# Mixing products ahead of the shift, six weight slots, and mix weights laid out unit by unit

## The edit

PE does the products of mix units 0 to 3 before, between and behind the steps of the shift, and all four `row_part` calls of block 0 after them; `w_used`, which frees a mix slot, is raised only there for these four. Units 4 and 5 get slots of their own, in the place of two spare slots, which the modulation weights take over afterwards. DVE makes the mix sums two units ahead; `combine` and `update_x` stand at other units, and the last mix sums stand ahead of the last two vector products. Units 0 and 1 are loaded ahead of the last four and the last two units of the shift, and the first two FFN units after the last modulation weights. The first-row sums of the shift take two columns per group in place of 32 per tile, the row patch goes to even and odd sums (four products in place of two), and the weights of the mix are laid out by the host so that each unit is one 8 KB piece per partition.

```diff
-    between = [3, 2, 3, 3, 3, 2] + [2] * 6 + [3] * 3 + [LATE]
+    between = [1, 3, 3, 3, 3, 3] + [3, 3, 2, 3, 3, 2, 3, 2] + [0, LATE]
-    runs, mix_after = [], []
-    for i, w in enumerate(mix_units):
+    runs, mix_after = [], [len(units) - 2 * SHIFT_LAST, len(units) - SHIFT_LAST]
+    for i in range(len(mix_units)):
         runs.append(others[:between[i]])
         others = others[between[i]:]
-        mix_after.append(len(units) - SHIFT_LAST * (i == 0))
-        units += [("up", 0), ("up", 1)] * (i == len(mix_units) - 1) + runs[-1]
+        if i + SUMS_LEAD < len(mix_units):
+            mix_after.append(len(units))
+        units += runs[-1]
+    units += [("up", 0), ("up", 1)]
...
-    COMBINE0 = 5
-    UPDATED = [7, 9, 13]
-    AHEAD = UPDATED[-1] + 1
+    COMBINED = [4, 8, 12]
+    UPDATED = [6, 9, 13]
+    SPARE_MIX = (MIX_SLOTS, MIX_SLOTS + 1)
...
-    mix_v = w_mix.rearrange("(k p) n -> p k n", p=P)
+    mix_v = w_mix.rearrange("(u p) (a n) -> u p a n", p=P, a=UK)
...
                 elif n < MIX_SLOTS:
                     sp.wait_ge(chan_sum, F_TILES)
+                elif n in SPARE_MIX:
+                    sp.wait_ge(modp_lo, DT)
+                    sp.wait_ge(nyquist_ready, 1)
                 else:
-                    sp.wait_ge(w_used, n - MIX_SLOTS + 1)
-                sp.dma_start(mixw[n % MIX_SLOTS][:, :, :],
-                             mix_v[:, UK * q:UK * (q + 1), COLS * d:COLS * (d + 1)])\
-                    .then_inc(mix_full[n % MIX_SLOTS], 16)
+                    before = max(m for m in range(n) if mix_slot(m) == mix_slot(n))
+                    sp.wait_ge(w_used, before + 1)
+                sp.dma_start(mixw[mix_slot(n)][:, :, :],
+                             mix_v[n])\
+                    .then_inc(mix_full[mix_slot(n)], 16)
...
+                for i, vector in enumerate((mods[:, SHIFT1, :], nyquist[:, :])):
+                    nc.vector.tensor_reduce(group_sums[:, i, :], vector.rearrange("p (g d) -> p g d", g=GROUPS),
+                                            mybir.AxisListType.X, ALU.add).then_inc(shift_ready, 1)
...
             mix_sums(0)
-            shift_vector()
+            mix_sums(1)
...
-            for n in range(MU):
-                if 1 <= n < AHEAD:
-                    mix_sums(n)
+            for n in range(MU - 1):
                 if n == 0:
-                    run_gemvs(0, 0, 2)
+                    run_gemvs(0)
+                    shift_vector()
+                if n + SUMS_LEAD < MU:
+                    mix_sums(n + SUMS_LEAD)
+                if n == 1:
+                    run_gemvs(1, 0, 2)
                     shift_token()
-                    run_gemvs(0, 2)
-                elif n < AHEAD:
+                    run_gemvs(1, 2)
+                elif n >= 2:
                     run_gemvs(n)
-                if n == AHEAD - 1:
-                    for later in range(AHEAD, MU - 1):
-                        mix_sums(later)
-                        run_gemvs(later)
-                if n == COMBINE0:
-                    combine(0)
+                if n in COMBINED:
+                    combine(COMBINED.index(n))
                 if n in UPDATED:
-                    y = UPDATED.index(n)
-                    if y >= 1:
-                        combine(y)
-                    if n == AHEAD - 1:
-                        mix_sums(MU - 1)
-                    update_x(y)
+                    update_x(UPDATED.index(n))
...
-                for k in range(DT):
-                    mm = nc.tensor.matmul(banks[0:FIRSTS, 4, 0:32], pick[:, GROUPS - 1 - k // GT:GROUPS - 1 - k // GT + FIRSTS], shift32[:, k, :],
-                                          start=(k == 0), stop=(k == DT - 1))
+                pe.wait_ge(shift_ready, 4)
+                for g in range(GROUPS):
+                    mm = nc.tensor.matmul(banks[0:FIRSTS, 4, 0:2], pick[:, GROUPS - 1 - g:GROUPS - 1 - g + FIRSTS],
+                                          group_sums[:, :, g], start=(g == 0), stop=(g == GROUPS - 1))
...
+            gemv_rows(SHIFT1, shift_tiles[0])
+            pe.wait_ge(f_done, 2 * F_TILES)
+            pe.wait_ge(f_zero, 1)
+            pe.wait_ge(w_lo, 1)
+            products(0)
+            gemv_rows(SHIFT1, shift_tiles[1])
+            pe.wait_ge(gemv_step, SCALE1_STEPS + SHIFT1_STEPS)
+            add_share(5, acc_a).then_inc(shift_added, 1)
+            pe.wait_ge(w_lo, 2)
+            products(1, (0,))
+            turn_rows(1, 7)
+            products(1, (1,))
+            transform_shift()
+            pe.wait_ge(w_lo, 3)
+            products(2)
+            turn_rows(2, 7, FT)
+            pe.wait_ge(w_lo, 4)
+            products(3)
+            pe.wait_ge(token_step, 10)
+            pe.wait_ge(w0_in, 48)
+            first_part(0)
+            for n in range(GROUPS):
+                row_part(n).then_inc(w_used, 1)
...
-        "g_final": a["g_final"].reshape(1, d), "w_mix": w_mix,
+        "g_final": a["g_final"].reshape(1, d), "w_mix": by_units(w_mix, 4, 512),
```

More of the change, by code:

```diff
@@ L56, in fourier_ffn_block @@
     SHARE = 4
+    SUMS_LEAD = 2
     SHIFT1, SCALE1, GATE1, SHIFT2, SCALE2, GATE2 = range(6)
@@ L124, in fourier_ffn_block, with mix_slot, mix_loads @@
     position = {w: u for u, w in enumerate(units)}
+    def mix_slot(n):
+        return n if n in SPARE_MIX else n % MIX_SLOTS
+    def mix_loads(n):
+        return 16 * sum(mix_slot(m) == mix_slot(n) for m in range(n + 1))
     def tables_before(w):
@@ L132, in step_at, with row_bank @@
         return p * PS + (U0 + i)
+    def row_bank(d):
+        return 4 * ((d + 1) % 2) if d else 7
     def used_before(i):
@@ L146, in taken_up @@
     def taken_up(u):
+        if not isinstance(u, int):
+            return first_after[u[1]]
         return len(units) + u if units[u][0] == "up" else u
-    holder = list(range(RAW)) + [None] * SPARE
+    first_after = {n: position[runs[n - SUMS_LEAD][-1]] for n in SPARE_MIX}
+    holder = list(range(RAW)) + [("mix", n) for n in SPARE_MIX] + [None] * (SPARE - len(SPARE_MIX))
     slot_at_unit, before_unit = list(range(RAW)), [None] * RAW
@@ L282, in fourier_ffn_block @@
         pick_r = place("pick_r", [P, PICK], F32R, region(PICK))
-        pair_of = small("pair_of", [P, 2])
+        pair_of = small("pair_of", [P, 4])
+        token_gap = small("token_gap", [P, F_TILES])
+        group_sums = small("group_sums", [P, 2, GROUPS])
         ssq_part = small("ssq_part", [P, TT, DB])
@@ L332, in fourier_ffn_block @@
         f_zero, pick_set = sem("f_zero"), sem("pick_set")
+        block_done = sem("block_done")
         pairs_set, row_sum, row_out, gate_sum = sem("pairs_set"), sem("row_sum"), sem("row_out"), sem("gate_sum")
         w0_in = sem("w0_in")
-        mix_full = [sem(f"mix_full{s}") for s in range(MIX_SLOTS)]
+        mix_full = [sem(f"mix_full{s}") for s in range(MIX_SLOTS + len(SPARE_MIX))]
         w_sum = sem("w_sum")
@@ L407, in consumed, with consumed_holder @@
                 return w_lo, MU + 2 * (w[1] + 1)
+            def consumed_holder(h):
+                return consumed(units[h]) if isinstance(h, int) else (w_used, h[1] + 1)
             def load(w, slot, chunk=0):
@@ L444, in _ @@
                 elif u >= RAW:
-                    sp.wait_ge(*consumed(units[before_unit[u]]))
+                    sp.wait_ge(*consumed_holder(before_unit[u]))
                 load(w, slot_at_unit[u])
@@ L454, in period @@
                     elif first:
-                        sp.wait_ge(*consumed(units[holder[ffn_slots[j]]]))
+                        sp.wait_ge(*consumed_holder(holder[ffn_slots[j]]))
                     else:
@@ L618, in even_copy @@
             def even_copy(d):
-                act.wait_ge(w_used, (DT // UK) * (d + 1))
+                act.wait_ge(block_done, d + 1)
                 if d >= 1:
@@ L626, in row_copy @@
             def row_copy(d):
-                act.wait_ge(row_sum, d + 1)
-                nc.scalar.activation(row_parts[:, :], banks[:, 4 * ((d + 1) % 2), 0:HALF], ACT.Copy).then_inc(row_out, 1)
+                if d == 0:
+                    act.wait_ge(w_used, GROUPS)
+                else:
+                    act.wait_ge(row_sum, d)
+                nc.scalar.activation(row_parts[:, :], banks[:, row_bank(d), 0:HALF], ACT.Copy).then_inc(row_out, 1)
             row_copy(0)
@@ L813, in _ @@
             dve.wait_ge(turned, 1)
-            nc.vector.tensor_tensor(pair_of[:, :], ident[:, 0:64:32], ident[:, 64:P:32], ALU.add).then_inc(pairs_set, 1)
+            nc.vector.tensor_tensor(pair_of[:, :], ident[:, 0:64:16], ident[:, 64:P:16], ALU.add).then_inc(pairs_set, 1)
             nc.vector.tensor_copy(c_t[:, :], banks[:, 1, 0:DT]).then_inc(vec_ready, 1)
@@ L996, in shift_token @@
                 nc.vector.tensor_tensor(two_first[:, 0:1], f0[:, 0:1], first[:, 0:1], ALU.add).then_inc(token_step, 1)
-                nc.vector.tensor_scalar(two_first[:, 1:2], first[:, 16:17], 0.5, None, ALU.mult).then_inc(token_step, 1)
```

(70 more changed lines are left out.)

20 lines of the change are left out of this document (10 added, 10 removed).

## The program it belongs to

```python
def _modulate(x, g, shift, scale):
    return _rmsnorm(x, g) * (1 + scale) + shift

def _sq_relu_mlp(h, w_in, w_out):
    return jnp.square(jax.nn.relu(h @ w_in)) @ w_out

def fourier_mix(h, w_out):
    b, n, d = h.shape
    hg = h.astype(jnp.float32).reshape(b, n, FNO_GROUPS, d // FNO_GROUPS)
    f = jnp.fft.fftn(hg, axes=(1, 3), norm='ortho').real
    return f.reshape(b, n, d).astype(h.dtype) @ w_out

# one layer; d 2048, 512 tokens, 4 groups, d_ff 8192
mod_x = (silu_c @ w_ada[i] + b_ada[i])[:, None, :]
sh1, sc1, ga1, sh2, sc2, ga2 = jnp.split(mod_x, N_ADA, axis=-1)
hx = _modulate(x, g_norm_mix[i], sh1, sc1)
ox = fourier_mix(hx, fno_w_out[j])
x = x + ga1 * ox
x = x + ga2 * _sq_relu_mlp(_modulate(x, g_norm_ffn[i], sh2, sc2), w_ffn_in[i], w_ffn_out[i])
return _rmsnorm(x, g_final)
```

## Baseline

| | |
|---|---|
| time, median of 3 | 1641.08 us (1639.21 to 1641.23) |
| profiled execution | 1637.52 us, its span 1635.7 us |
| PE, PEld, DVE, ACT busy | 97%, 75%, 78%, 34% of the span |
| HBM read, written | 263.71 MB, 8.39 MB |
| mix weight loads | 16 of 1024 KB, median 15.2 us from issue to landing |
| modulation weight loads into raw, into spare | 52 and 28 of 1024 KB, 8.5 and 12.7 us |

### Profiler output for the unedited kernel

The page is one execution under the profiler, slowest core; times in us unless marked ns, Lnnn a source line. Parts: engine busy times, 40 slices in busy tenths (PEclk is TensorE's granted clock), DMA queues, the critical chain, the costliest instruction groups (busy, mean ns, idle before and its releaser), DMA issues.

```text
span 1635.7 us, 18429 instructions
## 1 busy us (share of the span) xinstructions
PE 1581.6 (97%) x7025; PEld 1230.4 (75%) x7025; DVE 1270.5 (78%) x1182; ACT 549.3 (34%) x668; POOL 17.8 (1%) x32
## 2 busy tenths in 40 slices
PE   5999989999999999999999999999999999999997
PEld 4663333788888888888888888888888888888875
DVE  6758998868888888877777777777777777777878
ACT  5320112553333333333333333333333333333332
POOL 0000000100000000000000000000000000000000
PEclk9999999999999999999999999999999999999998
DMA  8999997724444444333333333333333333332352
GB/s 336 363 411 412 410 398 280 306 78 154 155 154 155 154 155 154 129 104 103 103 103 103 103 103 103 103 103 103 103 103 102 103 102 104 102 104 102 105 204 103
DMA packets 97035, 272.71 MB, mean 167 GB/s; under 512 B 4388, under 2 KB 5716, under 8 KB 85076
## 3 DMA queue, kind: packets, MB, share of 16 engines
q1 hardware_dynamic: 93664, 249.91, 42.5%
q0 software_dynamic: 3184, 22.14, 3.8%
q10 hardware_dynamic: 144, 0.07, 0.0%
HBM read 263.71 MB, written 8.39 MB: 166 GB/s over the span
## 4 chain that ended last, share of the span: by engine, by line
PE 82%; DVE 12%; DMA 2%; issue 2%; ACT 1%; SPq 0%; DVEq 0%; ACTq 0%
PE banks L1371 16%; PE banks L1372 16%; PE banks L1373 16%; PE banks L1708 11%; PE banks L1712 11%; PE banks L1710 11%; DVE acc_s L869 2%; DVE acc_a L869 2%; DVE acc_b L1070 1%; DVE mixw L967 1%; DMA raw<-in_w_ada 1%; DMA xres<-in_x 1%; DVE stp L1210 1%; PE banks L1389 1%; DMA raw<-in_w_ffn_out 1%
## 5 line engine op out<-in xcount | busy, mean ns | idle before, releaser
L1210 DVE TENSOR_TENSOR stp<-raw,stp 128x1024 fp32r<-128x1024 f32 x330 | 402.1, 1223 | 156.2 <-ACT stp L736 153.7
L736 ACT ACTIVATE stp<-raw 128x1024 fp32r<-128x1024 f32 x330 | 343.1, 1054 | 521.6 <-PE banks L1373 231.3
L1371 PE MATMUL banks<-acts,stp 128*128 128x512 f32 x1024 | 400.4, 391 | 0.2 <-DVE acts L1147 0.2
L1372 PE MATMUL banks<-acts,stp 128*128 128x512 f32 x1024 | 398.9, 390 | 0.0
L1373 PE MATMUL banks<-acts,stp 128*128 128x512 f32 x1024 | 398.9, 390 | 0.0
L1708 PE MATMUL banks<-stp,hid 128*128 128x512 f32 x840 | 326.9, 389 | 0.3 <-DVE stp L1210 0.3
L1712 PE MATMUL banks<-stp,hid 128*128 128x512 f32 x840 | 326.8, 389 | 0.0
L1710 PE MATMUL banks<-stp,hid 128*128 128x512 f32 x840 | 326.8, 389 | 0.0
L1231 DVE TENSOR_TENSOR dacc<-dacc,banks 128x1024 f32<-128x1024 f32 x202 | 245.6, 1216 | 14.3 <-PE banks L1712 14.3
L1371 PEld LDWEIGHTS banks<-acts,stp 128*128 128x128 f32 x1024 | 192.5, 188 | 40.5 <-DVE acts L1147 0.6
L1373 PEld LDWEIGHTS banks<-acts,stp 128*128 128x128 f32 x1024 | 192.5, 188 | 40.2
(11 more groups left out here) (203 smaller groups left out, 1243.0 us busy)
## 6 DMA issues: line engine op xcount, KB each, us to landing
raw<-in_w_ffn_in SPq DMA_DIRECT2D x64, 1024.0 KB, 7.3
raw<-in_w_ffn_out SPq DMA_DIRECT2D x64, 1024.0 KB, 5.1
raw<-in_w_ada SPq DMA_DIRECT2D x52, 1024.0 KB, 8.5
spare<-in_w_ada SPq DMA_DIRECT2D x28, 1024.0 KB, 12.7
mixw<-in_w_mix SPq DMA_DIRECT2D x16, 1024.0 KB, 15.2
gate_w<-in_w_ada POOLq DMA_DIRECT2D x16, 1024.0 KB, 5.3
xres<-in_x SPq DMA_DIRECT2D x4, 1024.0 KB, 11.7
xmix_d<-xres POOLq DMA_DIRECT2D x4, 1024.0 KB, 11.5
```

The lines of the kernel that those rows point to most:

```text
L736: nc.scalar.activation(stp[:, slot, 0, :, :], source.rearrange("p (a n) -> p a n", a=2), ACT.Copy).then_inc(w_hi, 1)
L1210: nc.vector.tensor_tensor(stp[:, slot, 1, :, :], source.rearrange("p (a n) -> p a n", a=2), stp[:, slot, 0, :, :].bitcast(F32), ALU.subtra ...
L1371: nc.tensor.matmul(bank, w_hi_ap, m_hi, start=first, stop=False)
L1372: nc.tensor.matmul(bank, w_hi_ap, m_lo, start=False, stop=False)
```

## A guess before measuring

Between 150 and 262 us DVE, the DMA engines and PE were taken as almost level limits, leaving only idle time to win: 6.3 + 2.4 - 2 = about 6.5 us, so 1634.5 us, between 1627 and 1644.

## Measured

Run time went up by 0.53%.

| | before | changed |
|---|---|---|
| median of 5 runs | 1639.21 us | 1647.43 us |
| ratio to before, 95% interval | 1 | 1.0053, [1.004, 1.0066] |
| span of the profiled execution | 1635.7 us | 1645.2 us |
| first FFN product on PE | 296.33 us | 306.55 us |
| from there to the end of the span | 1339.4 us | 1338.7 us |

The kernel became slower by 8.2 us by the medians (9.4 us in the two profiled executions), and the traces place all of the loss ahead of the FFN: PE starts there 10.2 us later and then needs the same time to the end.

What follows compares the result with a forecast made beforehand.

Steps and rivals of the forecast that it cites:

- the sum: Whole stage ahead of the FFN: 6.3 + 2.4 - 2 = about 6.5 us won, carried by PE to the end.
- 6.3 us at the tail: After the last vector product, up to PE's FFN start: idle time of the chain that would go, 6.3 us.
- 2.4 us at the front: At the front: one pair of sums (1.15 + 1.22 us) moves into time in which DVE is idle.
- 2 us for longer steps: Cost set against the gains: about 2 us for larger row ends, group sums and the longer token step.
- moving work about between 150 and 262 us removes nothing by itself: Between 150 and 262 us: DVE, DMA and PE limits almost level, DVE's work the same, so only idle time can be won.
- TensorE's waits of 5.23 and 3.75 us: PE's waits for DVE's mix sums: sums two units ahead should remove most of 5.23 and 3.75 us.
- the update of x was free to move: DVE between 150 and 262 us: the same three combine and update steps counted; no size given for moving one.
- 1.2 + 4.0 + 1.1 us: Tail pieces to go: steps after the last vector product 1.2, DVE's wait on ACT 4.0, PE's later FFN start 1.1 us.
- the 8 KB pieces would not raise the rate: Mix weight loads: larger pieces should not raise the DMA rate, already 407 GB/s from 100 to 150 us and 410 after.
- The rival, a stall of the sync queue behind mix slots, 1645 us: First four mix slots freed only after the shift: sync queue stalls some 10 us, about 1645 us; chance of slower 0.20.

## Review

### Why the prediction was wrong

**The main cause.** VectorE sets the time of the stage ahead of the FFN, in one fixed program order, and the change made it wait longer at two places. The steps of the shift came later on TensorE, behind its first products, and later in VectorE's own order, so VectorE's waits up to the token step (the patch of the first tokens) grew from 21.4 to 25.4 us. Moving the first update of x one unit forward put it ahead of the gate vector that it multiplies with: a wait of 5.76 us, where the kernel before did not wait for the gate. With these two parts put back (the shift ahead of the products on TensorE, the update one unit later), and all the rest of the change kept, the kernel took 1637.41 us, a ratio of 0.9993 [0.9984, 1.0002] to the kernel before.

**The step that failed: the sum.** It added up idle time that the change would take away (6.3 us at the tail, 2.4 us at the front), took off 2 us for longer steps, and had no term for waits that the new order adds on VectorE. Measured up to the first FFN product, the tail gave nothing (23.45 and 23.47 us), the front cost 4.0 us, the gate cost 5.3 us (5.76 us, less a wait of 0.47 us that went elsewhere), and the longer steps, a term set without a row, took about 1.0 us: together 10.3 us, against 10.2 us by which the FFN did start later, where 6.5 us earlier was forecast. (The terms as written add up to 6.7 us; beside this it does not matter.)

**That moving work about between 150 and 262 us removes nothing by itself: right as far as gains go, but a move can add a wait,** as the early update did. This first paragraph of the prediction already held the measure to use, VectorE's busy time of 49.0 of 50 us. The sum behind it did not go by that measure.

**That TensorE's waits of 5.23 and 3.75 us are time to be won: wrong, and given no number in the sum.** They are waits of an engine that does not set the end. The first of them did go, and a wait of 17.24 us came; the second stayed, at 3.72 us. The wait of 17.24 us did not set the time: with TensorE's gate sums one unit later its wait fell to 9.6 us and the time stayed at 1648.38 us; with VectorE's update one unit later its wait stayed at 17.2 us and the time fell to 1642.85 us. The Trainium skill, page Perfetto Trace Analysis, section Optimization Strategies, says that where the matmul engine idles for others, those on the critical path are to be optimized; the pair of runs agrees, as only the edit to VectorE's order paid. One share of the gate's delay does come from TensorE: behind its long wait its granted clock was 0.50 in place of 1.00, and six row sums of the gate took 5.46 us in place of 2.84 us. What that share costs in time is not shown.

**That a pair of sums moves into idle time at the front, 2.4 us: wrong in sign as the change stands.** The pair of sums did run earlier, but what VectorE waits for there, loads and then the shift, came later, and the idle time grew by 4.0 us. The shift vector ran at 128.31 us in place of 118.61 us, the token step at 145.27 us in place of 131.46 us. With the shift alone put back ahead of the products on TensorE they ran at 124.36 and 140.14 us, and the kernel took 1643.04 us, against 1647.43 us. There VectorE's three waits from the first mix weights to the token step summed to 17.7 us, against 19.0 us before: with the shift first, the pair fills some 1.3 us, and a new wait of 1.49 us for a load at 171 us takes that back.

**That the update of x was free to move: not seen.** The prediction counted "three combine and update steps" as the same work and did not ask when the gate is ready. The gate follows from VectorE's own 16 gate products by way of TensorE and ScalarE. These products end at 189.26 us in the changed kernel, in place of 177.71 us, behind two more pairs of sums, a combine step and the longer waits. The kernel before, with only this one step moved, took 1644.77 us against 1638.68 us.

**That 1.2 + 4.0 + 1.1 us go from the tail: wrong twice.** The two pieces called "issue" in the chain are no idle time: VectorE's timeline has two products of together 2.60 us from 260.93 us and the combine step at 263.45 us, so the first piece is the second product; and where the chain has the other piece, from 267.15 us, the timeline has the second half of the last mix sums (1.23 us from 267.09 us). The 4.0 us are idle time, but they follow from ScalarE's order (squares, then copies), which the change does not touch: 3.99 us before and 4.00 us after. Moving the copies ahead in the kernel before gave 1637.02 against 1638.17 us, not clear of no change, because waits of 2.20, 0.47 and 0.81 us came in their place further on.

**That the 8 KB pieces would not raise the rate: nearly right.** With the layout alone the rate between 150 and 200 us rose from 410 to 418 GB/s, and the time was 1638.50 against 1638.25 us. The Trainium skill, page Perfetto Trace Analysis, section DMA Optimizations, says that going from 2 KB to 4 or 8 KB pieces can raise throughput dramatically. Here it was 2%, and nothing in time, as the loads then waited for buffers that TensorE and VectorE had yet to free.

**The rival, a stall of the sync queue behind mix slots, 1645 us: the time came near, the cause was another.** The stall is in the trace (its longest wait for such a slot 18.8 us, against 8.3 us before; the DMA share 0.66 from 150 to 160 us), yet no wait of VectorE from 122 us on names a load. It costs time once VectorE is ahead. With the shift alone put back it was a wait of 1.49 us. With VectorE's shift steps and first update later, the ScalarE copies ahead of the squares and the shift ahead on TensorE, a wait of 5.56 us and one of 3.03 us for loads appeared, and that kernel took 1643.24 us.

### What to carry to other kernels

Find the engine whose busy time fills the stage, list its waits in its own timeline, and price a reordering by what it does to that list alone; waits of the other engines are not in the sum. Before a step moves forward in an in-order engine, look up when its inputs are ready, above all when they come from the same engine by way of two others, since the step then holds up everything behind it. Where one limit is lifted by some microseconds, expect the next one: here waits for loads, which the changed kernel did not have behind 122 us, took back 1.4 to 8.6 us with the slots as the change has them.

### What was not expected of the hardware

A DMA share of 1.02 to 1.04 over 100 us, at about 400 to 410 GB/s, was no sign of a limit in the kernel before: when VectorE was given 4.8 us of work earlier, the same loads were in time, and the kernel took 1633.45 against 1636.99 us. In the front, 100 to 130 us, VectorE's waits for the same loads varied between profiled executions of kernels that are alike up to there (5.35 to 7.45 us for the first mix unit in the kernels built on the one before). So FFN starts of single traces can differ where the medians do not: 298.28 us with the layout alone, against 296.33 us.
